# Norms by half tiles, next weights during the last unit, and the crowded flag in a register

### Which function is being tuned?

```python
for l in range(DEPTH):                      # two layers, x is 256 x 1024, float32
    h = rmsnorm(x, g_mix[l])
    proj = h @ w_in[l] + b_in[l]
    # attention, a state-space branch and a convolution, each gated
    merged = (gates[:, :, 0] * (att @ w_att_out[l]) + gates[:, :, 1] * (ssm @ w_ssm_out[l])
              + gates[:, :, 2] * (conv @ w_conv_out[l]))
    x = x + merged @ w_o[l]
    h = rmsnorm(x, g_ffn[l])
    if l % 2 == 0:                          # layer 0: one dense feed-forward, width 2816
        f = swiglu(h, ffn_w_gate[i], ffn_w_up[i], ffn_w_down[i])
    else:                                   # layer 1: 8 experts of width 3584, two for each token
        f = moe_swiglu(h, moe_w_router[i], moe_b_router[i], moe_w_gate[i], moe_w_up[i], moe_w_down[i])
    x = x + f.astype(dt)
return rmsnorm(x, g_final)

def rmsnorm(x, g):
    return x * lax.rsqrt(jnp.mean(x * x, axis=-1, keepdims=True) + EPS) * g
```

### What does the change do?

The sum of squares, its root and the scaling are taken by half tiles and by single tiles. Each bank of the last product is finished before the next is begun, and has a semaphore of its own, so that each quarter of the residual is added when its bank is done. An extra square root of no use to the result stands ahead of each norm's squares. TensorE transposes the eight blocks of tile 0 before those of tile 1. The high parts of the next stage's first two units and the first low part come ahead of the norm. The output leaves in four quarters, each after one VectorE operation that multiplies by the root and the gain together. ScalarE and VectorE load the flag into a register ahead of the loop over experts.

```diff
-            sp.wait_ge(g["final_in"], 1)
-            sp.dma_start(out[0].rearrange("(a p) d -> p a d", p=P), hn[:]).then_inc(g["out_done"], 16)
-            sp.wait_ge(g["out_done"], 16)
+            for n in range(2 * TT):
+                a, c = n // 2, slice(n % 2 * 512, n % 2 * 512 + 512)
+                sp.wait_ge(g["final_in"], n + 1)
+                sp.dma_start(out[0, a * P:(a + 1) * P, c], hn[:, a, c]).then_inc(g["out_done"], 16)
+            sp.wait_ge(g["out_done"], 16 * 2 * TT)
...
+                    act.wait_ge(g["pool_const"], 1)
+                else:
+                    if m < 3:
+                        high_until((split_at["dense"], split_at[1])[m - 1] + 1)
+                    act.wait_ge(S_["act_sd"], m * PER["act_sd"])
+                act.activation(st[:, m, 3], st[:, m - 1, 3] if m else ident[:, 0:TT],
+                               ACT.Sqrt).then_inc(S_["act_sd"], 1)
+                if m == 0:
                     act.wait_ge(g["x_in"], 16)
-                for a in range(TT):
+
+                def deviation(a):
+                    act.wait_ge(S_["dve_rv"], m * PER["dve_rv"] + a + 1)
+                    act.wait_ge(S_["act_sd"], m * PER["act_sd"] + a + 1)
+                    act.activation(st[:, m, 3, a:a + 1], st[:, m, 2, a:a + 1], ACT.Sqrt).then_inc(S_["act_sd"], 1)
+
+                for n in range(2 * TT):
+                    a, h = n // 2, n % 2
+                    c = slice(h * 512, (h + 1) * 512)
                     if m:
 
                         act.wait_ge(g["acc_read"] if m % 2 == 0 else S_["dve_wo"],
-                                    {1: 4, 2: 4, 3: 8, 4: 4 + 4 * NE}[m] - 2 * (TT - 1 - a))
-                    act.activation(hn[:, a], x_sb[:, a], ACT.Square, accum_out=st[:, m, 0, a:a + 1]).then_inc(S_["act_ss"], 1)
-                act.wait_ge(S_["dve_rv"], m * PER["dve_rv"] + 1)
-                act.activation(st[:, m, 2], st[:, m, 1], ACT.Sqrt).then_inc(S_["act_sd"], 1)
-                act.wait_ge(S_["act_sd"], m * PER["act_sd"] + 1)
-                act.activation(hn[:, 1], x_sb[:, 1], ACT.Copy, scale=st[:, m, 2, 1:2]).then_inc(S_["act_hn"], 1)
+                                    {1: 4, 2: 4, 3: 8, 4: 4 + 4 * NE}[m] - (3 - n))
+                    act.activation(hn[:, a, c], x_sb[:, a, c], ACT.Square, scale=D ** -0.5,
+                                   accum_out=st[:, m, h, a:a + 1]).then_inc(S_["act_ss"], 1)
+                    if n == 2:
+                        deviation(0)
+                deviation(1)
                 if gain is None:
                     return
+                act.wait_ge(S_["act_sd"], m * PER["act_sd"] + 3)
+                act.activation(hn[:, 1, 512:D], x_sb[:, 1, 512:D], ACT.Copy,
+                               scale=st[:, m, 3, 1:2]).then_inc(S_["act_hn"], 1)
                 if m == 0:
                     layer_params(0)
                 act.wait_ge(g["act_params"], m // 2 + 1)
-                if m < 3:
-
-                    high_until((0, split_at["dense"], split_at[1])[m] + 1)
+                if m == 0:
+                    high_until(1)
...
+                    act.wait_ge(g["dve_route"], 2)
+                    second_pass = act.value_load(crowded[0:1, 0:1], min_val=0, max_val=1)
                     with act.Fori(0, NE - 1) as e:
                         expert(e, body_units)
                     expert(NE - 1, last_units, last=True)
-                    with act.If(act.value_load(crowded[0:1, 0:1], min_val=0, max_val=1) > 0):
+                    with act.If(second_pass > 0):
...
+            def mean_square(m, a):
+                dve.wait_ge(S_["act_ss"], m * PER["act_ss"] + 2 * a + 2)
+                step(dve.scalar_tensor_tensor(st[:, m, 2, a:a + 1], st[:, m, 0, a:a + 1], EPS, st[:, m, 1, a:a + 1],
+                                              ALU.add, ALU.add))
+                step(dve.reciprocal(st[:, m, 2, a:a + 1], st[:, m, 2, a:a + 1]), S_["dve_rv"])
+
+            def residual(m, banks, sem):
+                if m < 3:
+                    low_until((split_at["dense"], split_at[1])[m - 1])
+                for n, b in enumerate(banks):
+                    if n == 3:
+                        mean_square(m, 0)
+                        dve.wait_ge(g["trunk_used"], split_at["dense"] if m == 1 else split_at[1] if m == 2
+                                    else len(place_of))
+                    elif m == 2:
+                        dve.wait_ge(g["pe_ffn"], n + 1)
+                    else:
+                        dve.wait_ge(S_["pe_wo"], m // 2 * PER["pe_wo"] + n + 1)
+                    xs = x_sb[:, n // 2, (n % 2) * 512:(n % 2 + 1) * 512]
+                    step(dve.tensor_tensor(xs, xs, bank[b][:, :], ALU.add), sem)
+
             def norm(m, gain):
-                dve.wait_ge(S_["act_ss"], m * PER["act_ss"] + 2)
-                step(dve.tensor_scalar(st[:, m, 1], st[:, m, 0], 1.0 / D, EPS, ALU.mult, ALU.add))
-                step(dve.reciprocal(st[:, m, 1], st[:, m, 1]), S_["dve_rv"])
-                dve.wait_ge(S_["act_sd"], m * PER["act_sd"] + 1)
-                step(dve.tensor_scalar(hn[:, 0], x_sb[:, 0], st[:, m, 2, 0:1], None, ALU.mult), S_["dve_hn"])
-                if gain is None:
-                    return
+                if m == 0:
+                    mean_square(0, 0)
+                dve.wait_ge(S_["act_sd"], m * PER["act_sd"] + 2)
+                step(dve.tensor_scalar(hn[:, 0], x_sb[:, 0], st[:, m, 3, 0:1], None, ALU.mult), S_["dve_hn"])
+                mean_square(m, 1)
+                dve.wait_ge(S_["act_sd"], m * PER["act_sd"] + 3)
+                step(dve.tensor_scalar(hn[:, 1, 0:512], x_sb[:, 1, 0:512], st[:, m, 3, 1:2], None, ALU.mult),
+                     S_["dve_hn"])
                 if m == 0:
                     dve.wait_ge(g["states_in"], 48)
                     step(dve.tensor_copy(ldt_row[:].rearrange("r (a s) -> r a s", a=2),
                                          ldt[:].rearrange("r (a o) -> r a o", o=1).to_broadcast([16, 2, S])), g["dve_const"])
                 dve.wait_ge(g["act_params"], m // 2 + 1)
-                if m < 3:
-                    low_until((0, split_at["dense"], split_at[1])[m])
+                if m == 0:
+                    low_until(0)
...
-                dve.wait_ge(g["trunk_used"], split_at[l] + U_MIX)
-                for n, b in enumerate((6, 7, 0, 1)):
-                    xs = x_sb[:, n // 2, (n % 2) * 512:(n % 2 + 1) * 512]
-                    step(dve.tensor_tensor(xs, xs, bank[b][:, :], ALU.add), S_["dve_wo"])
+                residual(2 * l + 1, (6, 7, 0, 1), S_["dve_wo"])
...
-                    dve.wait_ge(g["trunk_used"], split_at[1])
-                    for n in range(4):
-                        xs = x_sb[:, n // 2, (n % 2) * 512:(n % 2 + 1) * 512]
-                        step(dve.tensor_tensor(xs, xs, bank[n][:, :], ALU.add), g["acc_read"])
+                    residual(2, range(4), g["acc_read"])
...
+                    second_pass = dve.value_load(crowded[0:1, 0:1], min_val=0, max_val=1)
                     with dve.Fori(0, NE - 1) as e:
                         expert(e, e, body_units)
                     expert(NE - 1, NE - 1, last_units, last=True)
-                    with dve.If(dve.value_load(crowded[0:1, 0:1], min_val=0, max_val=1) > 0):
+                    with dve.If(second_pass > 0):
...
-            norm(4, None)
-            dve.wait_ge(S_["act_hn"], 5)
             dve.wait_ge(g["gain_in"], 16)
             for a in range(TT):
-                step(dve.tensor_tensor(hn[:, a], hn[:, a], g_final, ALU.mult), g["final_in"] if a else g["dve_order"])
+                mean_square(4, a)
+                dve.wait_ge(S_["act_sd"], 4 * PER["act_sd"] + a + 2)
+                for c in (slice(0, 512), slice(512, D)):
+                    dve.scalar_tensor_tensor(hn[:, a, c], x_sb[:, a, c], st[:, 4, 3, a:a + 1], g_final[:, c],
+                                             ALU.mult, ALU.mult).then_inc(g["final_in"], 1)
...
-                pe.wait_ge(S_["dve_hn"], m * PER["dve_hn"] + 1)
-                pe.wait_ge(S_["act_hn"], m * PER["act_hn"] + 1)
-                for b in range(4):
-                    for a in range(2):
-                        for tt in range(TT):
-                            k = 2 * b + a
-                            ins = pe.transpose(halves(b)[:, a, tt * P:(tt + 1) * P], hn[:, tt, k * P:(k + 1) * P], ident[:])
-                    ins.then_inc(S_["pe_tr"], 1)
+                for tt in range(TT):
+                    pe.wait_ge(S_["dve_hn"], m * PER["dve_hn"] + tt + 1)
+                    for k in range(KT):
+                        if tt and k == KT // 2:
+                            pe.wait_ge(S_["act_hn"], m * PER["act_hn"] + 1)
+                        ins = pe.transpose(halves(k // 2)[:, k % 2, tt * P:(tt + 1) * P], hn[:, tt, k * P:(k + 1) * P],
+                                           ident[:])
+                        if tt and k % 2:
```

(25 more changed lines are left out.)

### What does the profiler show before the change?

How to read it: one execution, slowest core, us unless ns; L and a number is a source line. 1 busy time by engine, 2 the same in 40 slices (tenths; PEclk the granted TensorE clock), 3 DMA queues, 4 the chain that set the end, 5 groups by cost and what they waited for, 6 DMA issues and landing times.

```text
span 1748.7 us, 24006 instructions
## 1 busy us (share of the span) xinstructions
PE 1659.9 (95%) x9104; PEld 1448.4 (83%) x9104; DVE 1353.8 (77%) x1142; ACT 1059.3 (61%) x960; POOL 259.0 (15%) x315
## 2 busy tenths in 40 slices
PE   6979998999899989699999999999999999999996
PEld 6979887999799988588888888888888888888885
DVE  6997456454479766488898998987988988988986
ACT  6545425344446443376776776776777777767774
POOL 2977500000164850000000000000000000000000
PEclk9999998999899999799999999999999999999998
DMA  7433353565444235689999999999999999999992
GB/s 202 153 97 97 110 168 123 191 192 178 136 146 136 87 103 169 216 323 346 359 363 339 356 360 348 359 364 346 351 360 346 352 369 343 355 355 356 352 373 98
DMA packets 236514, 453.78 MB, mean 259 GB/s; under 512 B 12842, under 2 KB 86858, under 8 KB 236442
## 3 DMA queue, kind: packets, MB, share of 16 engines
q1 hardware_dynamic: 235557, 451.51, 73.5%
q0 software_dynamic: 608, 1.21, 0.3%
q10 hardware_dynamic: 277, 0.08, 0.0%
HBM read 451.72 MB, written 1.05 MB: 259 GB/s over the span
## 4 chain that ended last, share of the span: by engine, by line
PE 72%; DVE 14%; POOL 6%; issue 4%; ACT 3%; DMA 1%; SPq 0%; DVEq 0%; ACTq 0%; POOLq 0%
PE bank L1314 21%; PE bank L1316 21%; PE bank L1315 21%; PE bank L1310 6%; DVE conv_acc L1010 3%; DVE raw_lo L867 2%; PE bank L1589 1%; DVE arena L975 1%; DVE unit_lo L1148 1%; POOL arena L509 1%; POOL arena L510 1%; ACT unit_hi L781 1%; ACT raw_hi L577 1%; DMA arena<-in_w_in 1%; DVE arena L964 1%
## 5 line engine op out<-in xcount | busy, mean ns | idle before, releaser
L1148 DVE TENSOR_TENSOR unit_lo<-arena,unit_hi 128x2048 fp32r<-128x2048 f32 x336 | 764.3, 2289 | 126.7 <-ACT unit_hi L781 126.0
L781 ACT ACTIVATE unit_hi<-arena 128x2048 fp32r<-128x2048 f32 x336 | 643.9, 1919 | 214.0 <-PE bank L1316 214.0
L1314 PE MATMUL bank<-unit_hi,picked_hi 128*128 128x512 f32 x896 | 354.5, 396 | 1.7 <-DVE unit_lo L1148 1.6
L1316 PE MATMUL bank<-unit_hi,picked_lo 128*128 128x512 f32 x896 | 349.6, 390 | 0.0
L1315 PE MATMUL bank<-unit_lo,picked_hi 128*128 128x512 f32 x896 | 348.9, 389 | 0.0
L1314 PE MATMUL bank<-hT_hi,raw_hi 128*128 128x256 f32 x960 | 279.8, 291 | 19.3 <-DVE raw_lo L867 12.2
L1315 PE MATMUL bank<-hT_lo,raw_hi 128*128 128x256 f32 x960 | 276.3, 288 | 0.0
L1316 PE MATMUL bank<-hT_hi,raw_lo 128*128 128x256 f32 x960 | 276.2, 288 | 0.0
L867 DVE TENSOR_TENSOR raw_lo<-arena,raw_hi 128x2048 fp32r<-128x2048 f32 x83 | 198.1, 2391 | 100.2 <-ACT raw_hi L577 99.4
L1314 PEld LDWEIGHTS bank<-hT_hi,raw_hi 128*128 128x128 f32 x960 | 189.3, 197 | 22.6 <-issue 13.6
L1314 PEld LDWEIGHTS bank<-unit_hi,picked_hi 128*128 128x128 f32 x896 | 168.2, 188 | 38.2 <-DVE unit_lo L1148 4.6
(11 more groups left out here) (317 smaller groups left out, 1897.5 us busy)
## 6 DMA issues: line engine op xcount, KB each, us to landing
arena<-in_moe_w_gate SPq DMA_DIRECT2D x112, 1024.0 KB, 6.8
arena<-in_moe_w_up SPq DMA_DIRECT2D x112, 1024.0 KB, 7.2
arena<-in_moe_w_down SPq DMA_DIRECT2D x112, 1024.0 KB, 6.7
arena<-in_w_in SPq DMA_DIRECT2D x42, 1024.0 KB, 5.2
arena<-in_ffn_w_gate SPq DMA_DIRECT2D x11, 1024.0 KB, 5.3
arena<-in_ffn_w_up SPq DMA_DIRECT2D x11, 1024.0 KB, 5.3
arena<-in_ffn_w_down SPq DMA_DIRECT2D x11, 1024.0 KB, 5.0
arena<-in_w_o SPq DMA_DIRECT2D x8, 1024.0 KB, 5.0
```

What stands on the lines that cost most here:

```text
L781: act.activation(unit_hi[:, q], unit_raw[:, r], ACT.Copy).then_inc(g["split_hi"], 1)
L1148: dve.tensor_tensor(unit_lo[:, q], unit_raw[:, r], unit_hi[:, q].bitcast(F32), ALU.subtract).then_inc(g["split_lo"], 1)
L1314: pe.matmul(o, lhs_hi, rhs_hi, start=first, stop=False)
L1316: return pe.matmul(o, lhs_lo, rhs_hi, start=False, stop=last)
```

### How long did it take before?

| what | value |
|---|---|
| time, median of 3 | 1750.74 us (1749.82 to 1750.83) |
| the profiled execution's own time | 1750.76 us |
| its span | 1748.7 us |
| TensorE matmul busy | 1659.9 us (95%) |
| VectorE busy | 1353.8 us (77%) |
| ScalarE busy | 1059.3 us (61%) |
| mean granted TensorE clock | 0.975 |
| chain that ended last | PE 72%, DVE 14%, POOL 6%, issue 4%, ACT 3%, DMA 1% |
| TensorE idle before the transposes of norms 1, 2, 3 | 6.92, 6.91, 6.98 us |

### What was expected?

TensorE was taken to bound the time, with the norms whole on its path; 6.5 us each at norms 1 and 2, 4.5 at norm 3 and 4 at the end sum to 21.5 us, giving 1729.5 us, range 1724 to 1737.

### Did it help?

The kernel now needs 1.3% less time.

The changed kernel took 1727.68 us (median of 4, 1727.57 to 1728.31), the kernel before in the same session 1750.28 us (1748.75 to 1750.83): a ratio of 0.9874, 95% interval 0.9861 to 0.9887, or 22.6 us less. The profiled execution took 1728.31 us and its span is 1726.5 us, against 1748.7 us before.

The account below looks back on a forecast made before the run.

Parts of the forecast that it names:

- TensorE bounds the time, and the norms lie whole on the path: At the four norms that follow a product: TensorE bounds before and after; it idles 6.9 us before the first transpose.
- Only the fourth quarter of the sum waits for the last product: Behind a stage's last product: one add of 0.69 us remains before tile 0's half square, root and scaling.
- Tile 0 is transposed before tile 1 is ready: Start of transposes in a norm: tile 0 some 2 us after the last product, tile 1 about 1 us later.
- The weight parts made under the last unit instead of between scaling and evacuation: Norms 1 and 2: two weight parts before the first hT_hi move under the last unit; norm 3 has none.
- The sizes at norms 1, 2 and 3: 6.5, 6.5 and 4.5 us saved: Last product to next first product: 5.3 us instead of 11.8 at norms 1 and 2; norm 3 saves 4.5 us.
- The clock was counted partly: Transposes of the norms: granted clock was 0.50; a 2 us gap may let it stay up, only partly counted.
- 4 us at the end: Output in quarters after the last norm: last leaves about 2 us earlier, a fourth as long; 4 us saved.
- The flag, loaded ahead of the loop over experts, costs a microsecond or two at most: Flag load moved ahead of the loop: costs at most a microsecond or two once, hidden or not.
- Norm 0 gives nothing: First norm of the kernel: it waits for the first weights, so the change gains nothing there.
- The sum of 21.5 us: Whole kernel: savings of 6.5 us each at norms 1 and 2, 4.5 at norm 3, 4 at the end.
- The way to a slower kernel: Table loads between square and root, delayed last units: four norms lose 2 us each, 1759 us; chance of slower 0.03.

### Why was the prediction right, and where a term missed?

The main cause of the measured outcome, 1750.28 to 1727.68 us: at each of the three norms between stages the serial chain from the last product of one stage to the first of the next became shorter, from 11.76, 11.89 and 10.28 us to 5.05, 5.06 and 5.05 us, which is 18.8 of the 22.2 us between the two profiled spans. TensorE has nothing else to do in that chain, and it is busy for 96% of the span, so what leaves the chain leaves the time. Three links were put back one at a time and each cost time; they overlap, so their costs do not add up. The early load of the square root's table and the squares by halves were not put back alone: that the load left the chain is read from the timeline of norm 1 (the load of 1.28 us ends at 259.24, 2.1 us ahead of the last product's end), and what each is worth is not shown by a run.

- **TensorE bounds the time, and the norms lie whole on the path.** Right: TensorE's idle time ahead of the transposes fell from 6.9 to 1.64 us, and the time fell with it.
- **Only the fourth quarter of the sum waits for the last product.** Right. With all four banks again finished together, three adds of 2.13 us came back behind the last product, each norm took 2.8 to 3.4 us more, and the kernel took 1736.11 us, 8.4 us above the changed one.
- **Tile 0 is transposed before tile 1 is ready.** Right. With the transposes held back until both tiles were scaled, each norm took 1.7 to 2.2 us more and the kernel 1732.72 us.
- **The weight parts made under the last unit instead of between scaling and evacuation.** Right, and on the path: put back, they held the first product back by 2.9 us at norms 1 and 2 and not at norm 3, and the kernel took 1734.54 us. The two ScalarE copies are 3.7 us long. The wait also let the clock fall to 0.50, and the stage behind norm 1 took 1.5 us more; the forecast had no term for the clock behind the norm.
- **The sizes at norms 1, 2 and 3: 6.5, 6.5 and 4.5 us saved.** They measured 6.7, 6.8 and 5.2. The clock was counted partly, and came in full: it stayed at 1.00 through a gap of 1.64 us, and the transposes took 2.19 us in two groups of eight instead of 3.65 us at 0.50. It is the smaller share of the gain. With useless products that kept the clock up in the kernel before, the transposes took 1.94 us and the kernel 1749.57 us against 1749.38: norm 3 became 0.97 us shorter, norm 1 no shorter and norm 2 0.85 us longer, as at these two the first product waited for the weight parts whatever the transposes took.
- **4 us at the end.** This term missed: it measured 2.05. One half of it held, that the last quarter's copy is shorter: its issue, taken to be 0.40 us long like the one before, begins at 1724.0, and from there to the end of the span there are 2.5 us, where the one copy of the whole output had 4.4. The other half, that it leaves 2 us earlier, did not: it left 6.4 us after the last add, where the whole output had left 6.5 us after it. VectorE stood idle for 2.27 us between its last add and the mean square. With VectorE's branch around the second pass left out, that wait was gone, and from the last add to the end there were 6.61 us instead of 8.87. Before, the same engine took its next step 1.3 us after its last add, 0.1 us after the end of ScalarE's squares, so whatever the branch cost there was covered by them. The forecast shortened the work that had covered it, and did not ask what was underneath.
- **The flag, loaded ahead of the loop over experts, costs a microsecond or two at most.** No such cost was seen: the stage from norm 3 to the last add took 1017.73 us with the load at either place. With the load put back behind the loop VectorE waited 3.18 us instead of 2.27 and the end was 0.9 us longer, one trace against another, so the sign was rather the other way.
- **Norm 0 gives nothing.** Right: the first product came at 19.32 us instead of 19.65, within the 19.2 to 19.7 us of the other kernels.
- **What the sum left out.** The stages between the norms are 1.1 us shorter in the profiled execution. For the stage behind norm 1, 0.37 us of this goes with the clock: in its first 10 us TensorE made 71 products at a granted clock of 0.84 before and 75 at 1.00 after. The rest is of the size by which such stages differ from trace to trace. The sum of 21.5 us and the measured 22.6 us thus agree partly by luck: an excess of 1.3 us at the norms and 1.4 us ahead of and between them makes up for 2 us missing at the end.

The way to a slower kernel, table loads between each square and root and a delayed last unit, did not come: one load of 1.28 us stands ahead of the squares of each norm, and none between square and root.

What the branch does is told by the traces. The Trainium skill, in "Runtime: NRT & Kernel Launch", section "Instruction fetch mechanics", says that "Branching breaks sequential prefetch" and that a jump out of what the engine holds must wait for a transfer of the target's instructions. The trace agrees so far: in the changed kernel two instruction packets move inside the 2.27 us, at about 1717.9 and 1718.6, and without the jump there is no wait, though one such packet moves there too, about 1 us after the last add (the trace does not tell for which engine). Why the same jump, with the load beside it, was done within 1.3 us in the kernel before and took 3.18 us with the load put back in the changed kernel is not settled; no run here varied where the target lies, so that the wait is such a transfer is not shown.

### What carries over to other kernels?

Where one stage's last product feeds a reduction that the next stage waits for, finish that product one bank at a time and put behind its end only what needs the last piece; table loads and copies of data that is already there go under the last unit. Undo the parts one by one rather than reading the worth of one from the old trace: the weight parts seemed worth 1.6 us a norm there and were worth 2.9 us once nothing else covered them. Count what a long wait of TensorE costs behind it too: 1.5 us in the stage behind norm 1, through the clock. And where a chain is shortened, look for what was hidden under it, a jump above all, before the whole length is booked as gain.

### What did the runs show of the hardware?

TensorE's clock was kept through a gap of 1.64 us at each of the three norms in all four kernels that had it (eight transposes took 1.09 to 1.10 us every time, at a granted clock of 1.00) and was 0.50 in the transposes after gaps of 6.9 us at all three. After gaps of 4.2 to 4.3 us (the old order of banks) the transposes had 0.50, 0.58 and 0.55, and after gaps of 3.15 us (transposes only after both tiles) 0.54, 0.54 and 0.58, as the fall came during them. In the latter case each norm took 1.7 to 2.2 us more, where the later start of the transposes alone was estimated at 1.3. The Trainium skill, in "TensorE: Matmul & The Clock Gate", part 1 on the clock gate, says that "the default state is throttled, and activity releases the throttle"; the trace agrees: in the kernel before, a product of 128x256 still took 0.41 us at 276.8, 7.7 us after TensorE had begun again with gaps, and 0.28 us from 277.2 on.

VectorE stood for 1.86 to 2.47 us at its jump over the second pass with the flag in a register, for 3.18 us with the flag loaded at the jump, and for 0.04 us without the branch. Four copies of 256 KB landed 2.1 us after their issue each (median), one of 1 MB 4.0 us after it.
